# Expert layers of a two-layer transformer: w2 products in plain fp32, w1 and w3 products in their own banks, row turns in halves

## The chip, the cores and the metric

The kernel runs on one core of a Trainium2 chip. The metric is the device time of one execution in microseconds. A core has TensorE (PE in the rows; its weight loads are PEld), VectorE (DVE), ScalarE (ACT), GpSimd (POOL) and SyncE (SP), which run their own instruction streams and wait for each other on semaphores, and 16 DMA engines that they share.

## What is computed

Two transformer layers over 640 tokens (128 of a prompt, 512 of a sample) with D = 1024. Each layer has a mixer (retention and latent attention in the first, differential attention in the second) and then a mixture of 16 experts, of which each token takes two. The change touches only the experts:

```python
hidden = silu(einsum('nd,edf->nef', xt, w1)) * einsum('nd,edf->nef', xt, w3)   # FF = 256
y = einsum('nef,efd->nd', hidden * combine[:, :, None], w2)                    # D = 1024
```

All is fp32. The kernel computes only the chosen experts for each token.

## The kernel before

**Turns.** The router sorts the tokens by expert into lists of 128. In each layer the 16 experts are done one after the other, 128 rows each; what an expert has beyond 128 rows goes into further chunks (2 in the first layer, 4 in the second), each a further pass of 128 rows with the same weights. A pass of 128 rows is called a turn here: 18 in the first layer and 20 in the second.

**Splitting.** A product that must be nearly exact runs in the type fp32r (tiles named `exact`). Each operand is split into a high part, an fp32r copy made by ScalarE, and a low part, operand minus high, made by VectorE or GpSimd; then three products are summed: high by high, high by low, low by high. For w1 and w3, stored side by side as 512 columns (w13), ScalarE (`split13`, L2133) and VectorE (L2190) split the next expert's weights in two halves during the present turn. For w2, ScalarE makes the high part (L2140) and GpSimd the low part (L2003); that of the first expert is made by ScalarE in the router (L1895) and VectorE (L2176).

**A turn on TensorE** runs in this order:
- `up` (L2032): 24 products of 128x512 into bank 2, k by k, three for each of 8 slices of D. The first 256 columns of the bank are then x@w1, the last 256 x@w3.
- `turn_half` twice (L2024): 8 transposes of the next turn's rows into banks 0 and 1.
- a wait for the hidden values: ScalarE's silu (L2142), then VectorE's product with the w3 half (L2196).
- `turn_h` (L2037): 2 transposes of the hidden values into bank 2.
- a wait for their high part (ScalarE, L2145); VectorE makes the low part (L2199).
- `down` (L2045, L2050): 12 products of 128x512 into banks 4 and 5, in fp32r.

Then ScalarE and VectorE copy one bank each to the output tile (L2150, L2204), and SP stores it. In a further chunk the lines are the same for TensorE, and L2156, L2129, L2159, L2162 (ScalarE), L2210, L2186, L2213, L2216 (VectorE) stand for the others. In the first turn of each layer TensorE also turns the rows of the first further chunk, between `turn_h` and `down`.

**Order and queues.** Each engine's order is the order of the code, written by hand; each waits in it. ScalarE's row copies of the next turn (L2124) stand between its silu and its copy of the hidden values; the split of the second half of w13 stands behind that copy. GpSimd fetches the rows two turns ahead with an indirect DMA (L1986 copies the list, L1988 issues it) and after that splits w2 of the next expert (L2003). SP refills a slot of w13 when `up` is done and a slot of w2 when the turn's output is stored; three slots go round.

## Time and profile before

| | us |
|---|---|
| median of 3 runs | 1767.76 |
| range of the 3 runs | 1764.75 to 1771.75 |
| the profiled execution | 1762.42 |
| its span, first to last instruction | 1760.4 |
| stage of the experts, first layer (742.53 to 938.80) | 196.27 |
| stage of the experts, second layer (1484.97 to 1703.80) | 218.83 |

Busy times over the whole span are 1424.0 us for TensorE (81%), 935.8 for VectorE (53%), 653.0 for ScalarE (37%) and 441.7 for GpSimd (25%). The two stages are 415.1 us, 23.6% of the span; all the rest is the same in both kernels but for the copy L1895 in the router.

How to read the rows: a timeline row gives the start in us from the start of the span, the time it covers, the engine, the line, the operation, what is written and read, and how many instructions were merged (x24); in brackets the idle time of the engine ahead of it and what ended that. A row of groups gives count, busy us and mean ns of one. A row of stretches gives the length, the busy us of each engine with counts, the granted TensorE clock as a share of full speed, the DMA engines' busy share, and GB/s.

### The profile page before, as it was taken

Reading aid. Unit: us, or ns where it says so; the run is one execution under the profiler, and the core shown is the slowest. Engines: PE = TensorE matmul, PEld = TensorE weight load, DVE = VectorE, ACT = ScalarE, POOL = GpSimd, SP = SyncE. Lnnn points to the kernel's source line nnn. Section 1 sums busy time; section 2 is a strip of 40 time slices with the busy share of each in tenths; the row PEclk is TensorE's granted clock in tenths of the full one; section 3 lists DMA queues with packets and bytes.
Section 4 is the critical chain, followed back from the end, with each engine's and each line's share of the span. In section 5 each row is a group of like instructions: output and inputs, shape, how many; then the busy total and the mean of one; then the engine's idle time right before and its main releaser. Section 6 shows DMA issues by size and latency. Waiting matters only on the chain. (4 is left out here: it accounts for less than half of the span.)

```text
span 1760.4 us, 23741 instructions
## 1 busy us (share of the span) xinstructions
PE 1424.0 (81%) x8635; PEld 1128.6 (64%) x8636; DVE 935.8 (53%) x1476; ACT 653.0 (37%) x1028; POOL 441.7 (25%) x206
## 2 busy tenths in 40 slices
PE   4699999946799899499993199997997884999960
PEld 1588888746466445377772199996995353677750
DVE  1312212176377264566785835426995655846648
ACT  2312121142354111256773311115774022746543
POOL 1100000022000023256785400000000251746556
PEclk9899999969799999599997599997997995999995
DMA  7466645510100820469994022201003505968863
GB/s 291 172 238 236 231 179 192 174 44 1 32 1 1 254 83 24 179 251 348 392 366 185 24 99 73 73 25 52 1 1 129 161 36 197 360 252 313 339 219 137
DMA packets 81534, 280.11 MB, mean 159 GB/s; under 512 B 12440, under 2 KB 35696, under 8 KB 59408
## 3 DMA queue, kind: packets, MB, share of 16 engines
q1 hardware_dynamic: 70464, 239.15, 37.2%
q0 software_dynamic: 10096, 36.33, 5.8%
q10 hardware_dynamic: 864, 3.15, 0.4%
q8 instruction: 71, 1.16, 0.3%
q14 instruction: 39, 0.32, 0.1%
HBM read 248.99 MB, written 34.85 MB: 161 GB/s over the span
## 5 line engine op out<-in xcount | busy, mean ns | idle before, releaser
L551 PEld LDWEIGHTS psum<-exact 128*128 128x128 f32 x3360 | 411.3, 191 | 59.1 <-issue 59.1
L551 PE MATMUL psum<-exact 128*128 128x258 f32 (+1 forms) x3360 | 421.2, 286 | 25.1 <-PEq L393 25.1
L2032 PE MATMUL psum<-exact,exact 128*128 128x512 f32 x912 | 223.9, 401 | 4.3 <-DVE exact L2190 2.6
L2032 PEld LDWEIGHTS psum<-exact,exact 128*128 128x128 f32 x912 | 172.3, 192 | 51.6 <-issue 11.8
L867 PE MATMUL psum<-higher 128*128 128x512 f32 x400 | 173.7, 594 | 2.7 <-PEq L794 2.7
L2003 POOL TENSOR_TENSOR exact<-lower,exact 128x2048 fp32r<-128x2048 f32 x30 | 143.4, 4780 | 57.1 <-ACT exact L2140 54.4
L637 DVE COPY lower<-psum 128x258 f32<-128x258 f32 (+1 forms) x70 | 29.7, 425 | 240.4 <-PE psum L551 240.4
L867 PEld LDWEIGHTS psum<-higher 128*128 128x128 f32 x400 | 75.8, 191 | 95.2 <-issue 93.7
L2190 DVE TENSOR_TENSOR exact<-higher,exact 128x2048 fp32r<-128x2048 f32 x40 | 111.9, 2798 | 41.8 <-ACT exact L2133 41.8
L595 ACT COPY lower<-psum 128x258 f32<-128x258 f32 (+1 forms) x70 | 26.2, 374 | 288.1 <-PE psum L551 288.1
L919 POOL MEMSET lower<- 128x1024 f32 x2 | 1.9, 957 | 497.0 <-POOLq L794 497.0
L2045 PE MATMUL psum<-exact,exact 128*128 128x512 f32 x304 | 81.2, 410 | 20.2 <-issue 16.6
L584 DVE TENSOR_TENSOR exact<-higher,exact 128x2064 fp32r<-128x2064 f32 (+1 forms) x26 | 59.9, 2302 | 59.9 <-ACT exact L578 59.9
L743 POOL TENSOR_TENSOR lower<-lower 128x1024 f32<-128x1024 f32 x18 | 49.6, 2758 | 161.9 <-DVE lower L942 149.1
L1019 POOL TENSOR_TENSOR higher<-lower 128x1024 f32<-128x1024 f32 x4 | 10.6, 2668 | 300.0 <-POOLq L659 300.0
L2133 ACT CAST exact<-higher 128x2048 fp32r<-128x2048 f32 x40 | 76.7, 1917 | 15.2 <-issue 12.5
L1988 POOL DMA_INDIRECT higher<-h_rows,higher x44 | 55.4, 1259 | 96.8 <-issue 96.8
L2045 PEld LDWEIGHTS psum<-exact,exact 128*128 128x128 f32 x304 | 55.1, 191 | 38.2 <-issue 22.9
L1986 POOL COPY higher<-lower 128x1 int32 (+1 forms) x44 | 66.7, 1516 | 48.6 <-POOLq L1764 45.9
L2190 DVE TENSOR_TENSOR exact<-lower,exact 128x2048 fp32r<-128x2048 f32 x20 | 59.7, 2987 | 24.9 <-ACT exact L2133 24.9
L1432 ACT ACTIVATE lower<-psum,higher 128x640 f32<-128x640 f32 (+1 forms) x80 | 56.0, 705 | 37.9 <-DVE higher L1394 37.9
L563 PE MATMUL psum<-higher,lower 128*32 128x512 f32 x384 | 55.8, 655 | 13.9 <-DMA higher<-in_ada_w 12.3
(314 smaller groups left out, 2338.3 us busy)
## 6 DMA issues: line engine op xcount, KB each, us to landing
lower<-in_moe_w SPq DMA_DIRECT2D x56, 1024.0 KB, 8.7
higher<-in_ada_w SPq DMA_DIRECT2D x48, 1024.0 KB, 4.8
higher<-in_moe_w SPq DMA_DIRECT2D x40, 1024.0 KB, 9.0
y_rows<-higher SPq DMA_DIRECT2D x32, 512.0 KB, 5.1
higher<-in_ev_w_in SPq DMA_DIRECT2D x15, 1032.0 KB, 6.8
higher<-in_od_w_in SPq DMA_DIRECT2D x11, 1024.0 KB, 4.9
lower<-mod_rows SPq DMA_DIRECT2D x16, 512.0 KB, 8.7
higher<-in_ev_w_out SPq DMA_DIRECT2D x4, 1536.0 KB, 12.5
```

Source lines behind the costliest of these rows:

```text
L551: last = T.matmul(bank(g % W_BANKS)[:, 0:cw], a, b[:, k], start=(k == 0 and m == 0), stop=(k == KD - 1 and m == 2))
L563: last = T.matmul(sums[32 * k:32 * k + 32, :], cond[:, half * HK + k, :], a_raw[(a - 1) % NA][:, k], start=(half == 0), stop=(half == 1))
L584: V.tensor_tensor(lo, chunk_of_k(w_raw, cw), whole(hi), ALU.subtract).then_inc(low, 1)
L867: last = T.matmul(bank(g % 4), feats[k][:, t * P:(t + 1) * P], wout[:, k, j * BANK:(j + 1) * BANK], start=(k == 0), stop=(k == kt - 1))
L1432: A.activation(e if nk == 1 else e.rearrange("p (a n) -> p a n", a=2), view(s, nk), ACT.Exp, bias=nmax[:, v:v + 1], accum_out=rsum[:, 0, v ...
L1986: nc.gpsimd.tensor_copy(rows[:, row:row + 1], tok_i[:, col:col + 1] if isinstance(col, int) else tok_i[:, bass.ds(col, 1)])
L1988: pool.indirect_dma_start(out=out, out_offset=None, in_=h2_rows, in_offset=bass.IndirectOffsetOnAxis(ap=rows[:, row:row + 1], axis=0)).the ...
L2003: nc.gpsimd.tensor_tensor(low2((s + 1) % 3), raw2((s + 1) % 3), whole(high2(1 - b)), ALU.subtract).then_inc(low_w2, 1)
L2032: last = T.matmul(bank(2), a[:, k, :], w, start=(k == 0 and m == 0), stop=(k == KD - 1 and m == 2))
L2045: T.matmul(bank(b0 + j), hh[:, f, :], w[:, f, j * BANK:(j + 1) * BANK], start=(f == 0 and w is first), stop=False)
L2133: A.copy(high13(s, h), raw13(s, h)).then_inc(high_w, 1)
L2190: V.tensor_tensor(low13(s, h), raw13(s, h), whole(high13(s, h)), ALU.subtract).then_inc(low_w, 1)
```

## The change

- `down` no longer splits anything: 4 products of 128x512 in fp32, of the hidden values (`hid_t`) with w2 as it was loaded. The high and low parts of w2 and of the hidden values go, with the instructions that made them: on ScalarE L2140, L1895 and L2145, on GpSimd L2003, on VectorE L2176 and L2199.
- `up` runs all products with w1's 256 columns into bank 2 and then all with w3's into bank 3: 48 products of 128x256 for 24 of 128x512. ScalarE's silu waits for the first half alone.
- The two halves of the rows' turn stand ahead of and behind `turn_h`; `turn_h` writes banks 2 and 3, and signals each transpose.
- The copy of the hidden values out of PSUM is shared: 128 columns by ScalarE, 128 by VectorE, each between other work that is reordered.
- ScalarE splits the second half of w13 right after silu, ahead of the row copies.
- TensorE itself now waits for w2's load.

```diff
                     def up(s, x_high, x_low, half, done):
-                        for k in range(KD):
-                            half(k)
-                            high, low = high13(s, k // HP)[:, k % HP], low13(s, k // HP)[:, k % HP]
-                            for m, (a, w) in enumerate(((x_high, high), (x_high, low), (x_low, high))):
-                                last = T.matmul(bank(2), a[:, k, :], w, start=(k == 0 and m == 0), stop=(k == KD - 1 and m == 2))
-                        last.then_inc(done, 1)
+                        for n in range(2):
+                            for k in range(KD):
+                                if n == 0:
+                                    half(k)
+                                high, low = (w(s, k // HP)[:, k % HP, n * FF:(n + 1) * FF] for w in (high13, low13))
+                                for m, (a, w) in enumerate(((x_high, high), (x_high, low), (x_low, high))):
+                                    last = T.matmul(bank(2 + n)[:, 0:FF], a[:, k, :], w, start=(k == 0 and m == 0), stop=(k == KD - 1 and m == 2))
+                            last.then_inc(done[n], 1)
...
-                    def down(b0, s, b, low_ready, done):
-                        first, second = high2(b), low2(s)
-                        for f in range(2):
-                            for w in (first, second):
-                                for j in range(2):
-                                    T.matmul(bank(b0 + j), hh[:, f, :], w[:, f, j * BANK:(j + 1) * BANK],
-                                             start=(f == 0 and w is first), stop=False)
-                        low_ready()
-                        for f in range(2):
-                            for j in range(2):
-                                last = T.matmul(bank(b0 + j), hl[:, f, :], first[:, f, j * BANK:(j + 1) * BANK], start=False, stop=(f == 1))
+                    def down(b0, s, done):
+                        w2 = raw2(s)
+                        for j in range(2):
+                            for f in range(2):
+                                last = T.matmul(bank(b0 + j), hid_t[:, f, :], w2[:, f, j * BANK:(j + 1) * BANK], start=(f == 0), stop=(f == 1))
                         last.then_inc(done, 1)
...
                         further(pool, e, chunk)
-                        if not last_of(e):
-                            pool.wait_ge(high_w2, e + 2)
-                            nc.gpsimd.tensor_tensor(low2((s + 1) % 3), raw2((s + 1) % 3), whole(high2(1 - b)),
-                                                    ALU.subtract).then_inc(low_w2, 1)
...
                         if not last_of(e):
                             split13(e + 1, s1, v1, 0)
-                            act.wait_ge(dn_in[s1], (v1 + 1) * 16)
-                            A.copy(high2(1 - b), raw2(s1)).then_inc(high_w2, 1)
-                        act.wait_ge(up_s, e + 1)
+                        act.wait_ge(up1_s, e + 1)
                         A.activation(gate, bank(2)[:, 0:FF], ACT.Silu).then_inc(silu_s, 1)
-                        x_of(e + 1)
-                        act.wait_ge(h_turned, e + 1)
-                        A.copy(hh, turned_h).then_inc(h_high, 1)
                         if not last_of(e):
                             split13(e + 1, s1, v1, 1)
+                        x_of(e + 1, 0)
+                        act.wait_ge(h_turned, e * 2 + 1)
+                        A.copy(hid_t[:, 0], bank(2)[:, 0:P]).then_inc(h_ca, 1)
+                        x_of(e + 1, 1)
...
                         dve.wait_ge(silu_s, e + 1)
-                        V.tensor_tensor(gate, bank(2)[:, FF:2 * FF], gate, ALU.mult).then_inc(hid_s, 1)
-                        x_of(e + 1)
-                        dve.wait_ge(h_high, e + 1)
-                        V.tensor_tensor(hl, turned_h, whole(hh), ALU.subtract).then_inc(h_low, 1)
+                        dve.wait_ge(up_s, e + 1)
+                        V.tensor_tensor(gate, bank(3)[:, 0:FF], gate, ALU.mult).then_inc(hid_s, 1)
+                        dve.wait_ge(h_turned, e * 2 + 2)
+                        V.tensor_copy(hid_t[:, 1], bank(3)[:, 0:P]).then_inc(h_cd, 1)
+                        for h in range(2):
+                            x_of(e + 1, h)
                         if not last_of(e):
                             split13(e + 1, (s + 1) % 3, 1)
```

TensorE in an expert of the loop, from the last product of `up` to the first of `down`, before (128x128 rows are transposes; L1938 loads a count; two more rows of L2045 and the 4 products of L2050 follow):

```order
L2032 MATMUL psum<-exact_2048_7464,exact_1024_6208 128x512
L2061 ISA
L1938 ISA
L1938 TENSOR_LOAD lower
L1938 ISA x2
L2064 REGISTER_ALU
L2024 MATMUL psum<-lower,higher 128x128 x8
L2067 REGISTER_ALU
L2037 MATMUL psum<-lower,higher 128x128 x2
L2045 MATMUL psum<-exact_2048_6613,exact_256_6211 128x512 x2
L2045 MATMUL psum<-exact_2048_6612,exact_256_6211 128x512 x2
```

The same place after:

```order
L2023 MATMUL psum<-exact_2048_7465,exact_1024_6205 128x256
L2045 ISA
L1930 ISA
L1930 TENSOR_LOAD lower
L1930 ISA x2
L2048 REGISTER_ALU
L2012 MATMUL psum<-lower,higher 128x128 x4
L2050 REGISTER_ALU
L2028 MATMUL psum<-lower,higher 128x128 x2
L2012 MATMUL psum<-lower,higher 128x128 x4
L2057 ISA
L2034 MATMUL psum<-lower,higher 128x512 x4
```

Four of the eight row transposes moved behind those of the hidden values, and four products from plain tiles stand where twelve from split ones stood.

ScalarE in the same expert before, from the split of the first half of w13 to the copy of the output (a CAST is the copy into fp32r; 128x2048 are weights, 128x512 rows, 128x256 hidden values):

```order
L2133 CAST exact_2048_7650<-higher 128x2048
L2140 CAST exact_2048_6186<-lower 128x2048
L2141 ISA
L2142 ACTIVATE higher<-psum 128x256
L2123 ISA
L2124 CAST exact_1024_6207<-psum 128x512
L2123 REGISTER_ALU
L2124 CAST exact_1024_6207<-psum 128x512
L2145 CAST exact_256_6211<-psum 128x256
L2133 CAST exact_2048_7668<-higher 128x2048
L2149 REGISTER_ALU
L2150 COPY higher<-psum 128x512
```

The same after:

```order
L2115 CAST exact_2048_7689<-higher 128x2048
L2121 ISA
L2122 ACTIVATE higher<-psum 128x256
L2115 CAST exact_2048_7707<-higher 128x2048
L2106 ISA
L2107 CAST exact_1024_6204<-psum 128x512
L2126 ISA
L2127 COPY higher<-psum 128x128
L2106 REGISTER_ALU
L2107 CAST exact_1024_6204<-psum 128x512
L2130 REGISTER_ALU
L2131 COPY higher<-psum 128x512
```

One weight copy is gone, the other moved ahead of the row copies, and the copy of the hidden values is half as wide and stands between the two row copies.

GpSimd at the end of an expert, before:

```order
L1986 COPY higher<-lower 128x1
L1988 DMA higher<-h_rows,higher 128x1024
L1945 REGISTER_ALU
L1945 COMPARE_AND_BRANCH
L1944 UNCONDITIONAL_BRANCH
L2002 REGISTER_ALU
L2003 TENSOR_TENSOR exact_2048_6699<-lower,exact_2048_6186 128x2048
```

and after, with the next expert's rows at its end:

```order
L1978 COPY higher<-lower 128x1
L1980 DMA higher<-h_rows,higher 128x1024
L1937 REGISTER_ALU
L1937 COMPARE_AND_BRANCH
L1936 UNCONDITIONAL_BRANCH
L1985 ISA
L1978 ISA
L1978 COPY higher<-lower 128x1
L1980 DMA higher<-h_rows,higher 128x1024
```

The subtraction between two fetches is gone, so that the next fetch stands right behind the last.

## Rows read from the trace of the kernel before

**Rows 1.** Stretches: the two expert stages, 18 and 20 turns.
```profile
742.53:938.80 196.27, 183.91 (x836) 142.06 (x836) 137.14 (x122) 126.25 (x138) 128.59 (x52) 0.98 0.84 319
1484.97:1703.80 218.83, 203.10 (x928) 158.59 (x928) 137.36 (x132) 130.75 (x148) 127.38 (x56) 0.98 0.79 295
```

**Rows 2.** Timeline of TensorE: one turn and the next turn's start.
```profile
852.92 5.75 PE L2032 MATMUL psum<-exact,exact 128*128 128x512 f32 x24
858.51 1.04 PE L2024 MATMUL psum<-lower,higher 128*128 128x128 f32 x8
859.61 0.44 PE L2037 MATMUL psum<-lower,higher 128*128 128x128 f32 x2
860.60 2.09 PE L2045 MATMUL psum<-exact,exact 128*128 128x512 f32 x8 [0.55 <-issue]
...
863.46 1.86 PE L2032 MATMUL psum<-exact,exact 128*128 128x512 f32 x7
```

**Rows 3.** Timeline of ScalarE in the same turn.
```profile
854.69 1.91 ACT L2133 CAST exact<-lower 128x2048 fp32r<-128x2048 f32 x1 [0.91 <-issue]
856.51 1.90 ACT L2140 CAST exact<-lower 128x2048 fp32r<-128x2048 f32 x1
858.71 0.39 ACT L2142 ACTIVATE higher<-psum 128x256 f32<-128x256 f32 x1 [0.31 <-PE psum L2032]
859.15 1.07 ACT L2124 CAST exact<-psum 128x512 fp32r<-128x512 f32 x2
860.11 0.39 ACT L2145 CAST exact<-psum 128x256 fp32r<-128x256 f32 x1
```

**Rows 4.** Timeline of VectorE in the same turn.
```profile
856.63 2.29 DVE L2190 TENSOR_TENSOR exact<-lower,exact 128x2048 fp32r<-128x2048 f32 x1 [1.14 <-ACT exact L2133]
859.13 0.42 DVE L2196 TENSOR_TENSOR higher<-psum,higher 128x256 f32<-128x256 f32 x1 [0.20 <-ACT higher L2142]
```

**Rows 5.** Groups by form, 1000 to 1190 us: fp32r products of 256 columns.
```profile
L551 PE MATMUL psum<-exact 128*128 128x256 f32 x1440 | 175.9, 286 | 12.0 <-PEq L393 12.0
```

**Rows 6.** The page's groups: fp32 products of 512 columns.
```profile
L867 PE MATMUL psum<-higher 128*128 128x512 f32 x400 | 173.7, 594 | 2.7 <-PEq L794 2.7
```

**Rows 7.** Groups by form: VectorE's copies of 128 columns from PSUM.
```profile
L1279 DVE COPY higher<-psum 128x128 f32<-128x128 f32 x20 | 5.8, 292 | 8.4 <-PE psum L1241 8.4
```

**Rows 8.** Timeline of VectorE and GpSimd as the first layer's experts begin.
```profile
733.43 2.29 DVE L2176 TENSOR_TENSOR exact<-lower,exact 128x2048 fp32r<-128x2048 f32 x1 [0.54 <-PEq L1764]
...
734.34 2.31 POOL L1988 DMA_INDIRECT higher<-h_rows,higher  x1 [0.84 <-issue]
...
740.76 0.99 POOL L1988 DMA_INDIRECT higher<-h_rows,higher  x1 [3.92 <-issue]
```

**Rows 9.** Timeline of TensorE: first turn of each layer.
```profile
740.01 1.97 PE L2024 MATMUL psum<-lower,higher 128*128 128x128 f32 x8 [7.34 <-DMA higher<-h_rows,higher]
742.53 8.63 PE L2032 MATMUL psum<-exact,exact 128*128 128x512 f32 x24 [0.55 <-DVE exact L2181]
...
1484.97 7.80 PE L2032 MATMUL psum<-exact,exact 128*128 128x512 f32 x24 [0.55 <-DVE exact L2181]
```

**Rows 10.** Timeline of GpSimd, VectorE and TensorE in the second turns.
```profile
753.11 4.61 POOL L2003 TENSOR_TENSOR exact<-lower,exact 128x2048 fp32r<-128x2048 f32 x1 [0.42 <-issue]
...
754.82 5.07 DVE L2190 TENSOR_TENSOR exact<-higher,exact 128x2048 fp32r<-128x2048 f32 x1 [0.95 <-ACT exact L2133]
...
760.03 3.00 PE L2032 MATMUL psum<-exact,exact 128*128 128x512 f32 x12 [0.83 <-DVE exact L2190]
...
1502.03 3.00 PE L2032 MATMUL psum<-exact,exact 128*128 128x512 f32 x12 [1.42 <-DVE exact L2190]
```

**Rows 11.** Timeline of TensorE: a chunk's turn that waits for fetched rows.
```profile
1548.60 1.09 PE L2024 MATMUL psum<-lower,higher 128*128 128x128 f32 x8 [0.90 <-DMA higher<-h_rows,higher]
...
1550.68 3.68 PE L2045 MATMUL psum<-exact,exact 128*128 128x512 f32 x8 [0.78 <-ACT exact L2159]
```

**Rows 12.** DMA issues from 800 to 910 us: count, size, us to landing.
```profile
lower<-in_moe_w SPq DMA_DIRECT2D x18, 1024.0 KB, 9.0
```

115 lines of the change are left out of this document (55 added, 60 removed).

## Prediction

> **What bounds the kernel now.** I read the stretches first: the two expert stages are 415.10 us for 38 turns, 10.92 us each, and TensorE is busy in 387.01 of them [rows 1]. Then one turn in the timelines. On TensorE it runs from 852.92 to 863.46, 10.54 us [rows 2]; the reader is to see that products follow on products and that only two places are not products: the row transposes, and the 0.55 us of idle time ahead of `down`. ScalarE's silu waits for the end of `up`, VectorE's product for silu, and `turn_h` for that product [rows 2 to 4], while the eight row transposes hide most of it; then `down` waits for ScalarE's copy of the hidden values, which stands behind two row copies [rows 3]. So a turn is bounded by TensorE, plus a short chain through ScalarE and VectorE between `up` and `down`. The rest of the stage time, 415.10 less 38 times 10.54 = 14.6 us, is stalls of single turns, which I looked for last [rows 9 to 11].
>
> **Part 1: `up` in 48 narrow products.** Products of 256 columns in the same type stand in the second layer's input projection: 1440 take 175.9 us, 0.122 each [rows 5]. 48 make 5.86 us. Before, `up` takes 858.51 less 852.92 = 5.59 [rows 2]. Cost: +0.27 a turn. The lower bound is half the pace of a wide product (5.59 / 24 / 2 = 0.116), which gives 0; I take the row with the same width.
>
> **Part 2: `down` in fp32.** The output projection has 200 fp32 products of 512 columns (10 groups of 12 and 10 of 8), and the page lists 400 records in 173.7 us [rows 6]: two records for each product, 0.434 each. Four products are 8 records, 3.47 us. Before, `down` to the next `up` is 863.46 less 860.60 = 2.86 [rows 2]. Cost: +0.61. It is all TensorE's own time, and no other work covers it.
>
> **Part 3: from the end of `up` to `down`.** Before, 860.60 less 858.51 = 2.09 [rows 2]. After, count from the first row transpose, T. The last narrow product begins 0.12 ahead of T and lasts 0.29 [rows 5], so VectorE's product, which finds silu done since the first half, begins near T + 0.20 (0.03 for the handoff, as from silu's end at 859.10 to 859.13 [rows 3, 4]) and ends at T + 0.62 [rows 4]. TensorE takes it up 0.06 later (859.55 to 859.61 [rows 2, 4]): `turn_h` ends at T + 0.68 + 0.44 = 1.12. VectorE's copy of 128 columns is 0.29 [rows 7], so with its handoff T + 1.44. ScalarE's copy of the other 128 columns is free to start at about the same time, after one row copy (two take 1.07, the first can start at T + 0.6 [rows 2, 3]), and takes no more than the 0.39 of 256 columns [rows 3]: T + 1.5. `down` begins 0.10 after the later (860.50 to 860.60 [rows 2, 3]): about T + 1.54. The second four row transposes lie in that wait and end before T + 1.4. Gain: 2.09 less 1.54 = 0.55 a turn.
>
> A turn is then 5.86 + 1.54 + 3.47 = 10.87, **+0.33** against 10.54, and 38 turns +12.5 us.
>
> **Part 4: stalls that go.** GpSimd's subtraction for w2 takes 4.61, and a VectorE split beside it takes 5.07 instead of 2.29 [rows 4, 10]; TensorE then stands 0.83 in the second turn of the first layer and 1.42 in that of the second [rows 10]. Where a chunk's rows come late, TensorE waits 0.90, and the first 8 products of `down` then take 3.68 instead of 2.09 [rows 2, 11]; the fetches stand in GpSimd's queue behind that subtraction. With it gone these have no cause left. What is late next in the second turn is TensorE itself. The rows shown make 0.83 + 1.42 + 0.90 + 1.59 = 4.7. All stalls are 14.6 less the two long first batches, 8.63 + 7.80 less twice 5.75 = 4.9 [rows 2, 9], which stay since TensorE idles 7.34 ahead of the first as before: 9.7. I take **-8** between 4.7 and 9.7, nearer the end at which all have this cause, since most of the rest are shorter copies of the same two.
>
> **Part 5: the start of a layer.** The first fetch's issue takes 2.31 on GpSimd beside VectorE's subtraction L2176, and ends at 736.65, 0.93 after that subtraction (735.72); an undisturbed issue takes 0.99 [rows 8]. TensorE waits for this fetch [rows 9]. L2176 goes: 1.3 earlier, twice, **-2.6** (between 0 and that). In the Trainium skill the page "SBUF — State Buffer" (Who interferes with whom) states that a VectorE operation on two SBUF inputs takes only the shared read interface and that descriptor generation needs the write interface, so that it would not be held up; it marks this as inferred. By that rule this part would be 0 and the sum 2.6 higher; the row shows the issue held up, and the row decides.
>
> **Part 6: first turns.** The eight transposes of the first chunk's rows now stand after the second half turn, with nothing left to wait for: they end near T + 1.4 + 1.0 [rows 2], 0.8 later than `down` could begin: **+1.6** for two layers.
>
> **Edits at nothing.** The ScalarE copy L2140 (1.90) and the low part of the hidden values were on no wait of TensorE in this turn [rows 2, 3]. ScalarE's second split now stands between silu and the row copies: its first split ends 3.68 after the turn's start [rows 3], silu 4.1, the second split 6.0, and the row copy is wanted at 5.86 + 0.6 = 6.46; the second half of `up` hides it, and if that cover goes, row copies, hidden copy and `down` come late by the same. It wants w13's second half 4.1 into the turn, where loads land in 9.0 [rows 12] and are issued about 20 us ahead (at the end of `up` two turns earlier). TensorE's new wait for w2 has all of TensorE queued behind it, but that load is issued more than two turns ahead: 0.
>
> **Sum.** +12.5 - 8 - 2.6 + 1.6 = +3.5 us. Against the profiled execution, 1762.42 (span 1760.4 and 2.0 around it), that is 1765.9. That execution lies 5.3 below the median, 1767.76; I forecast against the median: 1771.3, say **1771**, 0.2% longer. A measurement of this kernel can tell about 0.5% from no change, 8.8 us.
>
> **Rivals.**
> *VectorE's first split comes too late (slower).* It starts 3.71 into the turn and ends at 6.00 [rows 4]; the product behind it in VectorE's queue is now wanted at 5.86 + 0.20 = 6.06, where before it was wanted at 6.21. What is late goes straight into `turn_h` and `down`. For it: the margin is 0.06, and the split's start hangs on ScalarE's output copy and 0.91 of queue time after it [rows 3]. Against it: those hang on the end of `down` as before. It decides from 0.14 us a turn (5.3 / 38); at 0.2 it gives +7.6, 1779.
> *ScalarE's second split is late, so the gap isn't shortened (the change doesn't do what it says).* `down` stays 2.09 behind: +0.55 x 38 = 20.9, 1792. Against it: 0.46 of margin and the landing times above.
> *Narrow products cost half a wide one.* `up` stays at 5.59: -0.27 x 38 = -10.3, 1761, still within 0.5%. The 0.122 of rows 5 speaks against it.
> *The narrow pace is set by columns alone (faster).* If the 0.122 held only for its own place and the products here lost all of the 0.012 that separates it from 0.110, `up` would be 5.28: -0.58 x 38 = -22, 1749. In the Trainium skill "TensorE: Matmul & The Clock Gate" (Back-to-back issue gap) gives N / 2.4 + 2.5 ns, 109 ns at 256 columns, as an estimate 5.2 us for `up`. Rows 5 disagree over 1440 products, so it gets little.
>
> **How the numbers follow.** Forecast 0.62; VectorE late 0.22; ScalarE late 0.04; half a wide product 0.06; columns alone 0.04; the last 0.02 goes to a faster outcome that I don't see. Within 0.5%: 0.62 + 0.06 = 0.68. Slower: 0.26. Faster: 0.06. The range goes down to the third rival, 1761 (the best bound of part 4 alone gives 1769.6), and up to the first, with the worst bound of part 4 (+3.3): 1779 + 3.3, 1782. Beyond it lie ScalarE late, columns alone and the tail of the first rival, under 0.2.
>
> **What would show it.** The profile after should have turns of 10.8 to 10.9 with `up` at 5.86 (its 48 products 0.122 apart), `turn_h` 0.7 after the first row transpose, `down` near 1.54 and 3.47 long; no VectorE split over 2.4 us; no wait of TensorE in the second turns or for fetched rows; the first fetch issued in 1.0 us. If VectorE's product starts right at the end of L2190's successor instead of at the end of `up`, the first rival holds. The forecast is wrong on the fast side if the narrow products run below 0.115 apart or fp32 records below 0.40, and on the slow side if the gap to `down` stays above 1.7 or stalls of over 5 us remain.

## The result, and the profile after

The changed kernel takes 1776.29 us in the median (1772.91 to 1779.72, ten runs) against 1766.18 for the kernel before in the same comparison. The ratio is 1.0057, 95% interval 1.0045 to 1.0069: **10 us slower**, 0.57%. The forecast was 1771 and a gain or loss within 0.5%; the time lies inside the range, but on the other side of that bound. The profiled execution is 13.2 us longer in its span (1773.6 against 1760.4).

Of the page after, the engines' busy times and the groups that answer to those of before. The columns of a group are busy us and mean ns of one, then idle time ahead of it.

```profile
PE 1451.1 (82%) x9395; PEld 1152.1 (65%) x9396; DVE 895.7 (51%) x1474; ACT 591.8 (33%) x996; POOL 235.5 (13%) x176
...
L2023 PE MATMUL psum<-exact,exact 128*128 128x256 f32 x1824 | 244.7, 295 | 7.4 <-DVE exact L2170 6.3
...
L2170 DVE TENSOR_TENSOR exact<-higher,exact 128x2048 fp32r<-128x2048 f32 x40 | 91.5, 2287 | 49.7 <-ACT exact L2115 49.7
```

GpSimd and ScalarE were relieved as the diff says (441.7 to 235.5 us and 653.0 to 591.8), and VectorE's splits of w13 take 2.29 us on average. The one thing that is new and odd is the idle time ahead of L2023: 6.3 us of it put down to a single VectorE split. The stretches show where it lies: the two expert stages, then three pieces of the first.

```profile
740.11:949.17 209.06, 197.96 (x1196) 155.07 (x1196) 116.71 (x122) 97.51 (x123) 23.64 (x37) 0.97 0.81 300
1494.59:1717.04 222.45, 217.65 (x1328) 170.37 (x1328) 122.11 (x132) 101.96 (x133) 28.83 (x41) 0.99 0.79 291
840.00:849.00 9.00, 2.69 (x7) 0.94 (x6) 5.31 (x4) 2.48 (x2) 0.95 (x1) 0.80 1.01 365
845.40:852.00 6.60, 3.13 (x15) 3.17 (x16) 2.29 (x1) 1.04 (x1) 0.00 (x0) 0.50 0.87 329
852.30:862.00 9.70, 9.45 (x58) 7.09 (x57) 4.56 (x6) 3.88 (x6) 1.15 (x2) 1.00 0.47 164
```

Against [rows 1] the first stage is 12.8 us longer and the second 3.6, although both kernels run the same 18 and 20 turns. In the second stage the regular turns are longer, and stalls of single turns are gone that made up for a part of it. TensorE's timeline of a regular turn:

```profile
882.93 6.29 PE L2023 MATMUL psum<-exact,exact 128*128 128x256 f32 x48
889.06 0.60 PE L2012 MATMUL psum<-lower,higher 128*128 128x128 f32 x4
889.81 0.44 PE L2028 MATMUL psum<-lower,higher 128*128 128x128 f32 x2 [0.15 <-DVE higher L2177]
...
890.78 3.67 PE L2034 MATMUL psum<-lower,higher 128*128 128x512 f32 x8
893.89 1.38 PE L2023 MATMUL psum<-exact,exact 128*128 128x256 f32 x7
```

It lasts 10.96 us, against 10.54 in [rows 2]: 6.13 to the row transposes, 1.72 from there to `down`, 3.11 from `down` to the next `up`. The helpers in the same turn:

```profile
886.74 0.38 ACT L2122 ACTIVATE higher<-psum 128x256 f32<-128x256 f32 x1
...
889.33 0.42 DVE L2177 TENSOR_TENSOR higher<-psum,higher 128x256 f32<-128x256 f32 x1 [0.16 <-PE psum L2023]
...
890.18 0.27 ACT L2127 COPY higher<-psum 128x128 f32<-128x128 f32 x1
890.29 0.29 DVE L2179 COPY higher<-psum 128x128 f32<-128x128 f32 x1 [0.53 <-PE psum L2028]
```

Silu (L2122) is done 1.9 us ahead of the end of `up`, as meant; in [rows 3, 4] it began behind it. VectorE's copy ends at 890.58, and `down` begins 0.20 later.

The first stage has the same regular turns, and one turn of 17.86 us:

```profile
838.89 3.67 PE L2034 MATMUL psum<-lower,higher 128*128 128x512 f32 x8
848.87 7.41 PE L2023 MATMUL psum<-exact,exact 128*128 128x256 f32 x48 [6.31 <-DVE exact L2170]
...
860.95 2.23 PE L2023 MATMUL psum<-exact,exact 128*128 128x256 f32 x14
```

The profile names VectorE, but the split that this turn needs ended at 842.33; the one that ends at 848.77 is for the turn after. What lies at that place is the branch back of TensorE's loop: experts 1 to 6 are its first pass, 7 to 12 its second, and the turn that begins at 848.87 is that of expert 7. The branch itself shows it. A row gives the shortest, the median and the longest of its four executions on TensorE's sequencer, in ns (one behind each of the two passes, in two layers). After:

```profile
L1922 PEldq COMPARE_BRANCH  x4: 76/142/7588, 841.0 to 1682.4; - x4
```

Before:

```profile
L1930 PEldq COMPARE_BRANCH  x4: 76/146/223, 841.9 to 1671.9; - x4
```

The one of 7.59 us runs from 840.98 to 848.57. The loop's second pass is the same code as the first. The queue of instruction fetches tells the two kernels apart; a row is packets, MB, and share of the engines' time, and a packet here is 16,384 bytes. From 843 to 911 us, the kernel after:

```profile
q8 instruction: 9, 0.15, 0.9%
```

and the kernel before in the same stretch:

```profile
q8 instruction: 1, 0.02, 0.1%
```

Before, the second pass fetches hardly any code; after, it fetches the body again. TensorE stands from 842.56 on; from 845.4 to 852.0 the granted clock is 0.50 (1.2 GHz) and behind that 1.00 again (2.4 GHz), the last two stretches above, so that the turn of expert 7 also takes 12.08 instead of 10.97. Together the place costs 6.9 + 1.1 = 8.0 us. The second stage has no such turn.

### The profile page after: what moved, and what is told of

Same layout as the page of the kernel before. It is cut to its first block and busy times, and to the rows that moved or that the text cites. A ratio compares the mean times of both kernels' runs of the same rounds, so it can differ in the third digit from the quotient of the medians.

```text
span 1773.6 us, 25249 instructions
## 1 busy us (share of the span) xinstructions
PE 1451.1 (82%) x9395; PEld 1152.1 (65%) x9396; DVE 895.7 (51%) x1474; ACT 591.8 (33%) x996; POOL 235.5 (13%) x176
## 5 line engine op out<-in xcount | busy, mean ns | idle before, releaser
L2023 PE MATMUL psum<-exact,exact 128*128 128x256 f32 x1824 | 244.7, 295 | 7.4 <-DVE exact L2170 6.3
L2023 PEld LDWEIGHTS psum<-exact,exact 128*128 128x128 f32 x1824 | 229.3, 195 | 25.7 <-issue 23.9
L2034 PE MATMUL psum<-lower,higher 128*128 128x512 f32 x304 | 139.4, 601 | 3.1 <-issue 0.2
L2170 DVE TENSOR_TENSOR exact<-higher,exact 128x2048 fp32r<-128x2048 f32 x40 | 91.5, 2287 | 49.7 <-ACT exact L2115 49.7
L2034 PEld LDWEIGHTS psum<-lower,higher 128*128 128x128 f32 x304 | 54.6, 189 | 65.1 <-issue 63.9
L2107 ACT CAST exact<-psum 128x512 fp32r<-128x512 f32 x68 | 39.8, 585 | 86.7 <-PE psum L2012 86.7
L1980 POOL DMA_INDIRECT higher<-h_rows,higher x44 | 47.9, 1089 | 142.1 <-issue 142.1
L1352 PE MATMUL psum<-exact 64*128 64x320 f32 (+1 forms) x432 | 61.3, 339 | 6.0 <-PEq L1637 3.2
L1388 DVE TENSOR_REDUCE higher<-psum 128x1 f32<-128x640 f32 (+1 forms) x80 | 54.1, 713 | 14.8 <-PE psum L1352 14.1
L2012 PE MATMUL psum<-lower,higher 128*128 128x128 f32 x336 | 51.3, 280 | 12.3 <-DMA higher<-h_rows,higher 12.3
```

Source lines behind the costliest of these rows:

```text
L1352: last = T.matmul(out, qT(t, h, s, x), kT(h, s, y, k0, n), start=(m == 0), stop=(m == 2))
L1388: V.tensor_reduce(nmax[:, v:v + 1], view(s, nk), AX.X if nk == 1 else AX.XY, ALU.max, negate=True).then_inc(maxed, 1)
L2012: last = T.transpose(dst[:, k * P:(k + 1) * P], src[:, (h * HP + k) * P:(h * HP + k + 1) * P], ident)
L2023: last = T.matmul(bank(2 + n)[:, 0:FF], a[:, k, :], w, start=(k == 0 and m == 0), stop=(k == KD - 1 and m == 2))
L2034: last = T.matmul(bank(b0 + j), hid_t[:, f, :], w2[:, f, j * BANK:(j + 1) * BANK], start=(f == 0), stop=(f == 1))
L2170: V.tensor_tensor(low13(s, h), raw13(s, h), whole(high13(s, h)), ALU.subtract).then_inc(low_w, 1)
```

## The experiments

The theory from the two traces: the prediction's steps hold, and what they lack is **code**: 24 more products in each turn and as many in each further chunk, two instructions each, lengthen the loop's body on TensorE (about 1,750 instructions against 1,260, counted in the program), and where the body lies in memory decides whether the second pass has to fetch it again. The rival: the wait belongs to the new order of the work or to a transfer. The first four runs shift the code or shorten it.

**Run e1: the code moved by 225 instructions.** Empty instructions ahead of the first layer's experts, nothing else:

```diff
+                    pad(112)          # empty instructions on TensorE, first layer only
                     pe.wait_ge(picked, 1)
...
+                    pad(113)
```

> The changed kernel, with 225 empty instructions put on TensorE in the first layer's router, where it idles. Theory code: the 17.86 us turn in the first layer after (idle 6.31) is TensorE fetching its loop's code again, because the loop body (about 1750 instructions, 6.8 blocks of the 16384-byte fetches in the trace) lies so that it doesn't stay loaded; moved by 225 instructions it falls differently on the blocks, the stall leaves the first layer, and the first layer's second pass shows no more fetches: about 7 to 8 us less than the changed kernel, near 1768. Rival data: the wait is for VectorE's split or a late load, as the row's releaser says; the stall stays at the same turn, 1776.

Measured: 1804.86, ratio 1.0221 (1.0195 to 1.0248), far slower than either expected. Two causes. The empty instructions aren't free: TensorE stands 17.6 and 16.3 us ahead of the two router products where they are, and the first layer's experts begin at 761.84 instead of 740.11.

```profile
731.35 0.69 PE L1779 MATMUL psum<-higher,lower 128*128 128x80 f32 x2 [17.55 <-issue]
```

And the shift did not take the stall away, it brought a second one: from the turn of expert 6 to that of expert 7, over the branch back, it is 17.49 us in the first layer and 16.51 in the second, with the code fetched again in both second passes (8 packets from 854 to 912 us, 5 from 1607 to 1660); the turn behind it in the second layer, 17.31, waits once more. That empty code brings a stall to the other layer speaks against the weights, but the theory had expected it to leave the first, and the run by itself settles nothing of the price.

**Run e2: moved by 100 instructions,** 50 at each of the two places.

> The same with 100 empty instructions. Theory code: the body starts farther into a block and spans one block more in both layers; the stall stays in the first layer and one appears at the same turn of the second layer, with the loop's code fetched a second time there too: 1776 to 1784. Rival data: nothing changes, 1776, one stall in the first layer.

Measured: 1780.80, 1.0091 (1.0065 to 1.0116). In the first layer it is now 11.00 us from expert 6 to expert 7, and one packet is fetched from 843 to 911 us; TensorE's turn of expert 7 in the second layer:

```profile
1598.77 1.62 PE L2031 MATMUL psum<-exact,exact 128*128 128x256 f32 x6 [6.38 <-DVE exact L2178]
```

and its code fetches from 1592 to 1660 us:

```profile
q8 instruction: 8, 0.13, 0.9%
```

The stall went from the first layer to the second, with the same work in both. The time lies in the range of the theory, but the theory had the stall in both layers: that the place decides is borne out, which place is not. The 7 us less in the first are lost again in the second; the empty instructions cost 1.4 us ahead of the router's first product (8.07 of idle time against 6.66), and another 2.8 lie between the two layers' experts, in stages that hold none, which isn't explained.

**Run e3: a shorter body.** The further chunks alone get `up` in wide products again; the regular turns are those of the changed kernel.

```diff
-                            up(s, xh_o, xl_o, half, (o_up1, o_up))
+                            up_wide(s, xh_o, xl_o, half, o_up)     # 24 products of 512 columns, bank 2
```

> The changed kernel, but the further chunks' first products are wide again (24 of 512 columns in bank 2); the loop's code is 288 instructions shorter, and only 6 of 38 turns run other work. Theory code: no stall in either layer wherever the body lies, 7 to 8 us less than the changed kernel: near 1768. Rival data: the stall stays, 1776, give or take 2 for the six turns.

Measured: 1768.57, 1.0018 (1.0003 to 1.0034), 7.7 us under the changed kernel. One packet of code is fetched behind the first layer's branch and none in the rest of the second passes, no turn without a chunk is over 11.4 us but the first of each layer, and the regular turn is still 10.97.

**Run e4: wide products in all turns,** so that the body is shorter still, with everything else as in the changed kernel.

```diff
-                        up(s, xh, xl, half, (up1_s, up_s))
+                        up_wide(s, xh, xl, half, up_s)
```

> The changed kernel with wide first products in all turns: the rest of the change alone. Theory code: no stall (the body is shorter still). Theory of the turn (fp32 down costs more than the shorter gap gives back, and the narrow products pay for themselves): up 0.3 to 0.4 shorter, silu only after it, so down 0.4 later; turns stay at 10.9 to 11.0 and the time is near 1768 to 1772. Rival (the narrow products are what costs): turns fall to 10.6 and the time to 1758.

Measured: 1807.78, 1.0244 (1.0218 to 1.0269), which no theory had. No stall and no fetches at the branches; instead a regular turn of 12.13 us, with `down` 3.12 behind the row transposes. What TensorE waits for in the first stage:

```profile
PE psum L2042 <- ACT higher L2135: 15.6, 14, 1.2
```

L2135 is ScalarE's copy of the hidden values. The changed order puts the second split of w13 (1.9 us) between silu and the row copies; when silu can't start before the end of `up`, that split stands in front of the copy. So the new order of ScalarE's work needs the narrow columns: without them it costs 1.2 us a turn, in the way that the prediction describes under "Edits at nothing".

**Run e5: shifted so that neither layer has it.** 100 empty instructions ahead of the first layer's loop and 156 more ahead of the second's, in places where TensorE waits.

> The changed kernel with empty instructions on TensorE ahead of the expert stages (100 in the first layer's router, 156 in the second layer's router and ahead of its experts), so that the first layer's loop begins 100 instructions later in memory and the second's 256 later, which is one fetched piece of 16,384 bytes if an instruction takes 64. Nothing else differs. In the run with 100 empty instructions alone, layer 0 lost its 7.8 us stall at the branch back and layer 1 got one of 7 to 9 us. Theory of the code's place: the stall depends on where the loop's body lies against the fetched pieces, so now neither layer has it: no fetches of TensorE's code in the second passes of either loop, 1769 to 1771 us (1776.3 less 7.8, plus 1 to 2.5 for empty instructions that no wait covers). Rival (the stall is a matter of transfers or of the weights' arrival and only happened to move): one layer or both keep a gap of 6 to 8 us at the branch back, 1777 us or more.

Measured: 1773.22, 1.0038 (1.0021 to 1.0055). No layer has a stall, and in both second passes no fetch begins from the turn of expert 7 on; TensorE where the second layer's turn of expert 7 begins:

```profile
1588.37 3.67 PE L2042 MATMUL psum<-lower,higher 128*128 128x512 f32 x8
1591.48 6.31 PE L2031 MATMUL psum<-exact,exact 128*128 128x256 f32 x48
```

The 36 intervals from turn to turn sum to 400.4 us, against 408.6 in the changed kernel: 8.2 less with the work unchanged: 7.3 in the first layer, the stall's price, and 0.8 in the second layer's first turn. The time came out 2 us and more over what was expected, since the empty instructions cost 1.4 us ahead of the first layer's experts and 3.2 ahead of the second's (idle times of TensorE against those of the changed kernel) and not 1 to 2.5 in all. In the Trainium skill the page "Runtime: NRT & Kernel Launch" (Instruction fetch mechanics) states that TensorE's instructions are fetched in blocks of 16 KiB, 256 instructions, that 2048 fit, and that a taken branch to a target outside the current window of two blocks waits until the target is fetched. The stalls here agree with a wait at the branch, but not with a window of two blocks: in 20 of the 26 second passes of the thirteen kernels the branch takes under 0.25 us, with bodies of up to 1,750 instructions. Why such a body is held at one place and not at another no run shows.

**Run e6: the columns alone,** on the kernel before.

```diff
-                        for k in range(KD):
...
-                                last = T.matmul(bank(2), a[:, k, :], w, ...)
+                        for n in range(2):
+                            cols = slice(n * FF, (n + 1) * FF)
+                            for k in range(KD):
...
+                                    last = T.matmul(bank(2)[:, cols], a[:, k, :], w[..., cols], ...)
```

> The kernel before, with the columns part alone: the products of w1's columns first and then those of w3's, each 256 wide, all still in one bank, and the activation still waits for both; the split down products, the order of the rows' turns and all copies as before. The prediction's P1 alone gives 5.59 to 5.86 for a turn's up products, a regular turn of 10.8 us and 38 times 0.27 = +10.3 us: 1776 if the code's length costs nothing. The loop's body grows by 576 instructions, by 36,864 bytes, as far as that of the changed kernel, which has a stall in one layer of two: theory of the code's length gives one or two stalls of 6 to 8 us at the branches back on top, 1783 to 1792, with fetches in the second pass. Rival (narrow products cost no more than wide ones, or the stall belongs to the new order of the work): 1766 to 1776 and no fetches there.

Measured: 1801.1, 1.0191 (1.0162 to 1.0220), slower than expected by 9 us and more. A regular turn on TensorE:

```profile
782.28 5.92 PE L2035 MATMUL psum<-exact,exact 128*128 128x256 f32 x48
788.04 1.03 PE L2024 MATMUL psum<-lower,higher 128*128 128x128 f32 x8
...
792.98 1.29 PE L2035 MATMUL psum<-exact,exact 128*128 128x256 f32 x9
...
855.79 2.47 PE L2035 MATMUL psum<-exact,exact 128*128 128x256 f32 x10 [6.38 <-DVE exact L2193]
...
1621.04 4.18 PE L2035 MATMUL psum<-exact,exact 128*128 128x256 f32 x18 [5.37 <-issue]
```

It is 10.70 us long, `up` 5.76 against 5.59: P1 is +0.17 here, where 0.27 was taken. The last two rows are the branches back, now in both layers, with the work otherwise that of the kernel before: the stall belongs to the code's length and not to the new order. Worked out from the edits, bodies of up to 1,560 instructions (before, e3, e4, e7 to e11) have no stall, those of 1,750 (after, e1, e2, e5) none, one or two by their place, and this one of 1,840 has two. The two turns at the branches and the ones behind them cost 10.8 and 7.7 us over regular ones; a wait at 928.60, of 2.36 us and without a releaser, and the turn ahead of it cost some 6 more, and whether that is code too isn't shown. The rest of the excess is VectorE's split beside GpSimd's subtraction, in the second turns of the layers:

```profile
755.29 5.32 DVE L2193 TENSOR_TENSOR exact<-higher,exact 128x2048 fp32r<-128x2048 f32 x1 [0.95 <-ACT exact L2136]
...
760.75 6.05 PE L2035 MATMUL psum<-exact,exact 128*128 128x256 f32 x36 [2.55 <-DVE exact L2193]
```

**Run e7: the down part alone,** on the kernel before: `down` in fp32, no split of w2 or of the hidden values, ScalarE copies them whole.

```diff
-                        down(4, s, b, lambda: pe.wait_ge(h_low, e + 1), y_s)
+                        down(4, s, y_s)                 # 4 fp32 products of hid_t and raw w2
...
-                            A.copy(high2(1 - b), raw2(s1)).then_inc(high_w2, 1)
```

> The kernel before, with the down part alone: the down products unsplit in fp32, the transposed h copied whole by ScalarE, the splits of w2 and of h gone from ScalarE, VectorE and GpSimd; the up products 512 wide and the rows' turns in one piece as before. By the prediction's steps: P2 +0.61 a turn, the gap from the rows' turn to the down products unchanged at 2.09, so a regular turn of 11.15 us (38 times 0.61 = +23), less the stalls of the first turns, P4 -8, and less P5 -2.6: 1778 us (1775 to 1783). Rival for P4 and P5 (the stalls come from something else than GpSimd's split of w2 beside VectorE): they stay, VectorE's splits of w13 still take 2.8 to 4.5 us in the first turns, and the time is 1787 to 1790. The loop's body is shorter than before: no stall at the branch back by any theory.

Measured: 1772.64, 1.0040 (1.0023 to 1.0056), 5 us under what was expected and 2 under its range. TensorE's turn:

```profile
874.88 6.06 PE L2020 MATMUL psum<-exact,exact 128*128 128x512 f32 x24
880.77 1.04 PE L2012 MATMUL psum<-lower,higher 128*128 128x128 f32 x8
...
882.86 3.67 PE L2032 MATMUL psum<-lower,higher 128*128 128x512 f32 x8 [0.55 <-issue]
885.97 6.06 PE L2020 MATMUL psum<-exact,exact 128*128 128x512 f32 x24
```

11.09 us, with the gap of 2.09 unchanged: `up` and `down` together are 9.00 against 8.45, so P2 is +0.55. No VectorE split is over 2.3 us, the 36 intervals sum to 403.0 where 36 regular turns make 399.6, and the second turns have no wait for a split: with GpSimd's subtraction gone, P4's stalls go, without the columns. The first turns got 1.2 and 0.3 shorter besides, which wasn't expected.

**Run e8: one wait for two.** Run e3, with both copies of the hidden values reporting on one semaphore.

```diff
-                        pe.wait_ge(h_ca, e + 1)
-                        pe.wait_ge(h_cd, e + 1)
+                        pe.wait_ge(h_c, e * 2 + 2)
```

> The run with wide up products in the further chunks (1768.6 us, no stall at the branch back), with one more edit: the two copies of h report on one semaphore, so TensorE waits once for two counts ahead of the down products and not on two semaphores one after the other. Theory of the serial waits: the gap from the rows' turn to the down products falls from 1.73 to 1.55 us in the turns that have 1.73 (some 25 of them): 1764 us. Rival (the 1.73 is VectorE's product and copy that come 0.07 later and TensorE's wake, not the number of waits): the gap stays at 1.7 and the time within 1 us of 1768.6.

Measured: 1766.77, 1.0001 (0.9987 to 1.0015): no difference from the kernel before that can be told. TensorE:

```profile
866.02 6.25 PE L2023 MATMUL psum<-exact,exact 128*128 128x256 f32 x48
872.10 0.60 PE L2012 MATMUL psum<-lower,higher 128*128 128x128 f32 x4
...
873.72 3.67 PE L2042 MATMUL psum<-lower,higher 128*128 128x512 f32 x8
876.83 6.29 PE L2023 MATMUL psum<-exact,exact 128*128 128x256 f32 x48
```

The gap fell from 1.72 to 1.62, not to 1.55: the wait taken away is worth 0.10, and both theories are half right. The turn is now 10.81 to 10.88, the 10.87 of the prediction.

**Runs e9 to e11: a version that beats both.** Since P2 is the dear part and the columns the useful one, the split `down` of the kernel before was put back into e8, with the hidden values rounded by ScalarE and VectorE, half each.

```diff
-                        down(4, s, y_s)
+                        down(4, s, b, lambda: pe.wait_ge(h_low, e + 1), y_s)     # and the splits of w2 as before
...
+                        dve.wait_ge(h_c, e * 2 + 2)
+                        V.tensor_tensor(hl, turned_h, whole(hh), ALU.subtract).then_inc(h_low, 1)
```

> A try at a version faster than both kernels: the run with one semaphore for h (1766.8 us; regular turn 10.85 us, gap from the rows' turn to the down products 1.62) with the split down products of the kernel before put back: w2 split by ScalarE, GpSimd and once VectorE as before, h's two halves copied by ScalarE and VectorE, and one VectorE product for h's low part, under the first eight down products. By the prediction's steps, columns without P2: up 5.86, gap 1.62, down 2.86, a regular turn of 10.35 us against 10.54 before, 38 times -0.19 = -7; the first turns as in the changed kernel, +1.6; P4 and P5 not gained, since GpSimd's split is back: 1760 us (1756 to 1764). Rival (VectorE's longer chain, 0.42 us more in each turn, or GpSimd's split beside its splits of w13 makes more turns wait, as the run with the columns alone had four waits of up to 6.4 us): 1766 to 1775. The code of a turn is some 10 instructions longer than in the run with one semaphore, still shorter than the changed kernel's: no stall at the branch back.

Measured: 1774.58, 1.0043 (1.0024 to 1.0062), in the rival's range, but in the regular turns for a reason that neither had. ScalarE's rows in one turn, whose `up` runs from 847.92 to 853.76:

```profile
851.77 1.90 ACT L2146 CAST exact<-lower 128x2048 fp32r<-128x2048 f32 x1
853.57 0.38 ACT L2148 ACTIVATE higher<-psum 128x256 f32<-128x256 f32 x1
853.84 1.89 ACT L2139 CAST exact<-higher 128x2048 fp32r<-128x2048 f32 x1
...
856.11 0.28 ACT L2153 CAST exact<-psum 128x128 fp32r<-128x128 f32 x1
```

The rounding of w2 (L2146) stands ahead of silu again, so silu starts at the end of `up`, and the copy of the hidden values comes 2.35 behind the row transposes; `down` follows at 2.72. The columns' early silu was to be had only because the fp32 `down` frees ScalarE. So e10 moves that rounding behind the row copies:

> The columns with the split down products (1774.6 us, regular turn 11.18 us), with one copy moved: ScalarE rounds w2 (1.90 us) after both halves of the next rows and not ahead of the activation. In that run the activation began 2.2 us after it could, at the end of the up products, and the gap from the rows' turn to the down products was 2.1 to 2.6 us. Theory of ScalarE's order: the activation now begins half way through the up products, the copy of h comes 0.5 us after the rows' turn, the gap is 1.62, a regular turn 5.9 + 1.62 + 2.85 = 10.4 us, 0.8 less than in that run: 1774.6 less 34 times 0.75 = 1749, or 1760 by way of the kernel before (38 times -0.19 = -7): between these, near 1756. Rival (the gap is VectorE's longer chain or GpSimd's split beside VectorE's, which now lies beside the first split of w13): the gap stays over 2 us, or the up products wait 1 us and more, and the time is 1768 or more.

Measured: 1775.67, 1.0052 (1.0038 to 1.0066), as the rival had it. VectorE's split and GpSimd's subtraction in a regular turn, from the timelines of the two engines:

```profile
883.90 4.01 DVE L2200 TENSOR_TENSOR exact<-higher,exact 128x2048 fp32r<-128x2048 f32 x1 [2.04 <-ACT exact L2139]
```

```profile
879.95 5.81 POOL L2003 TENSOR_TENSOR exact<-lower,exact 128x2048 fp32r<-128x2048 f32 x1 [1.90 <-ACT exact L2155]
```

They now meet just ahead of the product that `turn_h` waits for: 4.01 instead of 2.29, and regular turns of 11.65. The ends tell how they meet: VectorE's split ends at 887.91, 2.15 us behind GpSimd's subtraction (885.76). So does every split of over 2.5 us in the four kernels with that subtraction beside the splits (before, e6, e9, e10: 91 splits, 2.15 to 2.16 behind it). VectorE doesn't share the time with the subtraction; nearly all of the split runs behind its end. Turns that GpSimd leaves alone show what the order is worth:

```profile
800.03 5.87 PE L2035 MATMUL psum<-exact,exact 128*128 128x256 f32 x48
...
810.20 5.92 PE L2035 MATMUL psum<-exact,exact 128*128 128x256 f32 x48
```

10.17 us. Run e11 gives the subtraction to VectorE, at the start of the turn that uses it:

```diff
-                            nc.gpsimd.tensor_tensor(low2((s + 1) % 3), raw2((s + 1) % 3), whole(high2(1 - b)), ...)
...
+                        dve.wait_ge(high_w2, e + 1)
+                        V.tensor_tensor(low2(s), raw2(s), whole(high2(b)), ALU.subtract).then_inc(low_w2, 1)
```

> The run before this one (columns with split down products, ScalarE's copy of w2 late; 1775.7 us), with one more edit: the subtraction that makes w2's low part goes from GpSimd to VectorE, at the start of the turn that uses it. In that run GpSimd's subtraction took 5.7 to 5.8 us and VectorE's split of w13 beside it 4.01 us, a regular turn 11.65 us; the turns in which they didn't meet took 10.17. Theory (it is GpSimd beside VectorE that costs the time): no VectorE split takes over 2.35 us; VectorE is then busy 9.9 us a turn and sets the pace, a regular turn of 10.3 to 10.5 us, so about 1.15 us less in some 25 turns, 1775.7 - 29 = 1747, or by way of the kernel before (38 times -0.1, its 14 us of stalls in single turns mostly gone, first turns +1.6) 1754: between 1747 and 1757, faster than both kernels. Rival (VectorE's chain is too long whoever does it): 11 us and more a turn, 1765 or more.

Measured: **1757.92, 0.9939 (0.9920 to 0.9958)**, 10 us faster than the kernel before and faster than both, 1 us beyond the slow end of what was expected. VectorE's groups in the first stage:

```profile
L2194 DVE TENSOR_TENSOR exact<-higher,exact 128x2048 fp32r<-128x2048 f32 x20 | 45.6, 2282 | 0.5 <-ACT exact L2135 0.5
L2198 DVE TENSOR_TENSOR exact<-lower,exact 128x2048 fp32r<-128x2048 f32 x16 | 36.6, 2290 | 8.5 <-issue 8.5
L2194 DVE TENSOR_TENSOR exact<-lower,exact 128x2048 fp32r<-128x2048 f32 x10 | 22.8, 2283 | 0.6 <-ACT exact L2135 0.6
```

46 splits where the kernel before has 30, and none slowed. TensorE's regular turn:

```profile
872.57 5.92 PE L2031 MATMUL psum<-exact,exact 128*128 128x256 f32 x48
...
879.39 0.44 PE L2044 MATMUL psum<-lower,higher 128*128 128x128 f32 x2 [0.46 <-DVE higher L2203]
...
883.11 1.12 PE L2031 MATMUL psum<-exact,exact 128*128 128x256 f32 x8
```

10.54 us, no shorter than before: VectorE, late with its product by 0.46, now sets the pace. The 36 intervals sum to 391.9 us against 393.7, the first layer's experts begin 3.2 us earlier, and the two spans differ by 3.5. That is less than the 10 us between the medians: the profiled execution of the kernel before lies 3.8 us under its median, and which stretch makes it so isn't known. What is shown is that P4's slowed splits go without P2's price. They do not go for nothing: in the layers' second turns VectorE has two splits queued ahead of its product, and TensorE waits 2.69 and 2.56 us for it.

```profile
761.87 0.44 PE L2044 MATMUL psum<-lower,higher 128*128 128x128 f32 x2 [2.69 <-DVE higher L2203]
```

These two turns take 15.01 and 14.20 us, some 8 over regular ones, and are what is left to gain in this version.

The runs side by side; the gap is from the first row transpose to `down`, and the sum is over the 36 intervals from turn to turn inside the two stages, all read from TensorE's timelines.

| kernel | regular turn | gap | sum of 36 | ratio |
|---|---|---|---|---|
| before | 10.54 | 2.09 | 393.7 | 1 |
| after | 10.97 | 1.73 | 408.6 | 1.0057 |
| e2, stall in the second layer | 10.98 | 1.73 | 408.7 | 1.0091 |
| e5, no stall | 10.98 | 1.73 | 400.4 | 1.0038 |
| e3, chunks wide, no stall | 10.97 | 1.73 | 400.0 | 1.0018 |
| e8, one wait | 10.87 | 1.62 | 397.0 | 1.0001 |
| e7, down alone | 11.10 | 2.09 | 403.0 | 1.0040 |
| e6, columns alone | 10.71 | 2.09 | 428.4 | 1.0191 |
| e4, up wide | 12.13 | 3.12 | 433.1 | 1.0244 |
| e11, split on VectorE | 10.58 | 2.00 | 391.9 | 0.9939 |

## Why the prediction was right or wrong

The trace allows the sum to be made again, against the 13.2 us between the two spans (the medians differ by 10.1; the profiled execution of the kernel before lies 3.8 under its own).

- **P1 and P2, right together.** +0.88 a turn was forecast; `up` and `down` are 6.13 + 3.11 = 9.24 against 8.45, +0.79. Each by itself is off, `up` 6.13 for 5.86 and `down` 3.11 for 3.47, since the first product of `up` is listed 0.03 behind the start of `down`'s last record and so a part of `down` is counted in `up`. The runs with one part each give +0.17 (e6) and +0.55 (e7) where 0.27 and 0.61 were taken: the rows of other stages [rows 5, 6] were good prices, a little high.
- **P3, the step that was mis-sized.** 1.54 was forecast for the gap and 1.73 is the rule; 1.55 stands in the six turns of further chunks. What was missed is a wait instruction behind the one that blocks. In the trace of the turn above TensorE's wait for VectorE's copy is over at 890.62, a further wait, for things long done, at 890.73, and `down` begins at 890.78. In the chunks, and in run e8, the wait that blocks is the last, and `down` begins 0.06 behind it: that is 0.10. Another 0.07 is VectorE's product, which begins 0.27 behind the first row transpose and not 0.20; in these turns it has a wait instruction of its own ahead of it, in the chunks none that blocks. So the turn is +0.43 and not +0.33; for the 36 turns that are not first turns, +15.5 instead of 12.
- **P4, right.** -8 was forecast. Beyond regular and first turns the stages of before hold 9.3 us of stalls, those of after 0.8 besides the one at the branch: -8.5. [rows 10, 11] have no successor: no split is slowed, and no `up` waits for one.
- **P5, right in size.** From the router's last product to the experts' first the kernel after is 1.2 us shorter in the first layer and about 1.3 in the second, where 1.3 each was taken; the first fetch's issue takes 1.05 instead of 2.31. The rule in the Trainium skill's page "SBUF — State Buffer" (Who interferes with whom) that would have made it 0 is not borne out here.
- **P6, right where it can be read.** `down` comes 2.34 behind the first row transpose in the first turns, where T + 2.4 was added up. The first turns are 13.93 and 13.86 against 13.68 and 12.66, +1.5 together; by the forecast it was 2.3 (1.6 here and 0.33 for each as for any turn). Their `up` varies (8.47 and 7.64 before, 8.55 and 8.49 after, 7.20 and 7.31 in e3), so that their time by itself shows no step.
- **What no step held: the loop's code.** +8.0, at one place, of which e5 takes 7.3 away. The edits were costed by the time of what they add on the engine; that 24 products more in each turn and chunk are also 576 instructions more in the loop's body was seen in the change and priced at nothing, without naming it. This is the distance between "no change that can be told" and the measured loss: e3, which shortens the body, is at 1.0018, and e5, which takes the stall away with the body as it is, is 8.1 us over the kernel before in its comparison, of which 4.6 are its empty instructions. That leaves, as an estimate, 3.5, the sum that was forecast.

15.5 - 8.5 - 2.5 + 1.5 + 8.0 = 14.0, against 13.2; the 0.8 left is no more than the two executions differ by ahead of the experts (1.2 us), in stages that the change doesn't touch.

Of the rivals, VectorE's first split was seldom late: the product follows the end of `up` in nearly every turn (889.33 above), since that split ends 0.16 ahead of it. In three turns, which begin at 754.04, 1508.45 and 1596.04, the product does wait for the split, 0.5, 0.3 and 0.3 us, too little to decide anything. ScalarE's second split wasn't late. Narrow products cost what [rows 5] say, 0.120 each in e6. That the range holds the time is luck: none of the cases that set its ends had the stall.

## What to carry to other kernels

Count what an edit adds to the body of a loop, not only to its time: here a loop whose body was held ran its next pass without fetches, and one that wasn't stood for 5 to 6 us at the branch, in a place that depended on where the code lay. Where an idle time's releaser makes no sense, look at the branches of the engine's sequencer. An edit that frees one engine and one that starts another's work earlier can be worth something only together; cost the orders, not the parts. Let the wait that blocks be the last ahead of the work. And where one engine's subtraction only runs when another's is over, one engine doing both can be quicker than sharing.

## What the runs showed of the hardware

- A stall at a loop's branch back in six of the 26 second passes of the thirteen kernels: the branch took 5.3 to 7.6 us on TensorE's sequencer, and TensorE stood 5.0 to 6.4, each time with code fetched again in pieces of 16,384 bytes. In the other twenty the branch took under 0.25 us. In the 13 us behind the stall the granted clock was 0.79 to 0.88 on the mean, and 0.56 in the second layer of e1. Empty instructions ahead of the loop move the stall from layer to layer. Whether the fetch waits behind the weights' transfers (the DMA engines' share was 1.01 in that stretch) wasn't tried.
- Empty instructions that raise a semaphore took about 0.15 us each on TensorE where nothing covered them: 8.07 us of idle time with 50 of them at one place (e2), 17.55 with 112 (e1).
- A wait instruction behind the wait that blocks cost TensorE 0.10 us (a gap of 1.72 against 1.62 in e8), though what it waited for was long done.
- An fp32 product's last record overlaps the next product's start: behind `down` in fp32 the first product of `up` is listed 0.52 us ahead of the second, where the others follow 0.12 apart.
- GpSimd's subtraction over 128x2048 took 4.6 to 6.1 us. VectorE's beside it, 2.29 us when alone, took up to 7.3 (e9) and ended 2.15 to 2.16 us behind GpSimd's in all 91 cases. VectorE does GpSimd's subtraction, too, in 2.29.
